# One wait less on GpSimd in the recurrence loop of a streaming encoder layer

## Chip, core and metric

The kernel runs on one core of a Trainium2 chip. The metric is the time of one execution on the device in microseconds. A profiled execution gives the trace, from which all rows below are read.

## What is computed

One inference step of a hybrid encoder layer, for a prompt of 1024 rows and a sample of 64 rows, in fp32. The part that matters here is the recurrent branch (RG-LRU), over 1024 channels in 8 blocks of 128:

```
u = hn @ w_in                       # xa, za, q, k, v, zb, iq, ik, iw
xa_c = causal_conv(xa, width 4)
r  = sigmoid(xa_c @ w_r + b_r);  gi = sigmoid(xa_c @ w_i + b_i)     # per block of 128 channels
a  = exp(-8 * r * softplus(-lambda))
b  = sqrt(1 - a^2) * gi * xa_c
h[t] = a[t] * h[t-1] + b[t]
ya = rms_norm(h, g_a) * silu(za)
```

Beside it stands a sparse attention: an indexer scores all keys, the best 256 (144 for the sample) of each row are kept, and softmax attention runs over these. Both branches are normalised, gated and projected by w_out.

## The kernel before

The five engines run written-out programs that are tied by semaphores; the order on each engine is fixed by hand. Activations lie with channels on the 128 partitions and 1092 columns (1024 prompt rows, 4 columns of padding, 64 sample rows). For fp32 accuracy each operand of a matmul is split into a rounded high part (ScalarE, names in _hi) and the rest (a subtraction on GpSimd or VectorE, names in _lo), and each product is three matmuls (L554 to L556).

After the indexer the kernel comes to a loop of 8 steps, one for each channel block. In a step

- TensorE projects the block's za and xa (72 matmuls each, 128x364), then multiplies the convolved block by the two gate matrices (18 matmuls on conv_hi and conv_lo), and adds 16 small matmuls for a gate vector of the layer.
- ScalarE reads the projections (silu_z, padded, gate_r, gate_i, L1084 and L1086), takes exponentials and roots (decay_t, mult), the first convolution tap (conv, L1206), rounds the convolved block (conv_hi, L1211) and the next weights (w_hi, L1069). Its read into silu_z waits for the y_a of the step before.
- VectorE does rounds of the top-k selection (MAX8, L1980, and MATCH_REPLACE8, L1984) on the score rows, and between them its part of the recurrence: the multiply L2014, the three further taps (L2006), the multiply L2023, the scan over positions (hidden, L2028), a copy of its last columns (lasts, L2030) and y_a (L2033). Then come the selection rounds over the other tiles.
- GpSimd does the low parts of the weights (w_lo, L876), of the gate matrices (gw_lo, L915) and of the convolved block (conv_lo, L919), the product gate_i * conv (L924), and the square of hidden and its running sum (L929, L931).
- SyncE's queue issues the transfers: the weight columns of later steps, and the store of y_a.

Steps 0 to 6 are a loop on each engine, step 7 is written out. The semaphore `lru` is counted up 7 times in a step by VectorE; the count i * 7 + 6 says that the scan of step i is done, and i * 7 + 8 that y_a of step i is done. On GpSimd, `square_hidden` waits for the first of these. In step 7 its order is gate_conv, scale_zb, split_w, square_hidden.

After the loop VectorE finishes the selection and turns the scores into masks (bias, L2092); the attention starts with VectorE's row maximum of the first masked logits (L2140), and TensorE goes on with the last projection beside it.

Of the kernel before, what the change touches and what calls it, by code (L numbers as in the profile page):

```python
# [235 lines left out]
def build(nc, a):  # L236
    def sem(name):
        return nc.alloc_semaphore(name)
# [251 lines left out]
    lru = sem("lru")  # L490
# [68 lines left out]
    with block:  # L559
# [304 lines left out]
        def _(pool):  # L864
# [8 lines left out]
            def split_w(j, slot, width=P):  # L873

                pool.wait_ge(w_hi_done, j + 1)
                pool.tensor_tensor(w_lo[:, slot, :, 0:width], w_raw[:, slot, :, 0:width],  # L876
                                   f32(w_hi[:, slot, :, 0:width]), ALU.subtract).then_inc(w_lo_done, 1)
# [35 lines left out]
            def split_gates(i):  # L913
                pool.wait_ge(gw_hi_done, i + 1)
                pool.tensor_tensor(gw_lo[:, :, :], gw_raw[:, :, :], f32(gw_hi[:, :, :]), ALU.subtract).then_inc(gw_lo_done, 1)  # L915

            def split_conv(i):
                pool.wait_ge(conv_hi_done, i + 1)
                pool.tensor_tensor(conv_lo[:, :], conv[:, :], f32(conv_hi[:, :]), ALU.subtract).then_inc(conv_lo_done, 1)  # L919

            def gate_conv(i):

                pool.wait_ge(set_read, i * 12 + (3 * S_LRU + 15))
                pool.tensor_tensor(gate_i[:, :], gate_i[:, :], conv[:, :], ALU.mult).then_inc(gated_u, 1)  # L924

            def square_hidden(i):

                pool.wait_ge(lru, i * 7 + 6)
                pool.tensor_tensor(mult[:, :], hidden[:, :], hidden[:, :], ALU.mult).then_inc(hsq_step, 1)  # L929
                pool.wait_ge(hsq_step, i * 2 + 2)  # L930
                pool.tensor_tensor(hsq[:, :], hsq[:, :], mult[:, :], ALU.add).then_inc(hsq_step, 1)  # L931
# [6 lines left out]
            with pool.Fori(0, 7) as i:  # L938
                gate_conv(i)
                split_gates(i + 1)  # L940

                pool.wait_ge(lru, i * 7 + 8)
                split_w(i * 2 + (J_LRU + 5), (J_LRU + 1) % 2)
                split_conv(i + 1)
                square_hidden(i)
                split_w(i * 2 + (J_LRU + 6), J_LRU % 2)
# [1309 lines left out]
```

## Time and profile before

| | |
|---|---|
| time, median of 3 runs | 1115.02 us (1114.59 to 1118.68) |
| time of the profiled execution | 1114.59 us |
| its span, first to last instruction | 1112.8 us |
| mean granted clock of TensorE | 0.981 of full |
| TensorE / VectorE / ScalarE / GpSimd busy | 94% / 75% / 45% / 34% of the span |

A row of a timeline has the start (us from the span's start), the duration (us), the engine (PE TensorE, DVE VectorE, ACT ScalarE, POOL GpSimd), the line, the operation, output and inputs with their shapes, the count, and in brackets the idle time before it with what ended it. Recorded matmuls overlap, so TensorE's busy time also covers small gaps. GpSimd's durations are less exact than the others'.

### The profile page before, as it was taken

The numbers are of one execution on the slowest core, as the hardware profiler recorded it, in microseconds if no ns is written. First come the engines' busy times: TensorE is split into PE (matmuls) and PEld (weight loads), VectorE is DVE, ScalarE is ACT, GpSimd is POOL, SyncE is SP. The second block draws the span as 40 slices with busy tenths as digits, with TensorE's granted clock in tenths as the row PEclk, the third lists the DMA queues.
The fourth block names the chain that finished last, engine by engine and source line by source line (L and its number), as shares of the span: only waits on it lengthen the run. The fifth ranks groups of instructions, "written<-read, shape, count | busy, mean of one in ns | idle before, by whom it ended". The sixth has DMA issues, their size and how long they took to land.

```text
span 1112.8 us, 16575 instructions
## 1 busy us (share of the span) xinstructions
PE 1042.3 (94%) x5914; PEld 935.0 (84%) x5914; DVE 839.2 (75%) x1643; ACT 497.5 (45%) x827; POOL 380.3 (34%) x247
## 2 busy tenths in 40 slices
PE   6989898999999999999999997989899899999995
PEld 3679766799999999999999996778788778888873
DVE  1577699999998899999999995667766646543345
ACT  4432365421122677777764235566655524111111
POOL 0122366421111355555557462144231332212120
PEclk9989899999999999999999998999999999999998
DMA  9612001133234122222223432233331337233221
GB/s 298 198 43 67 19 1 40 40 99 96 79 99 109 55 81 81 81 81 69 76 77 101 153 122 87 62 90 96 95 95 29 96 95 236 59 112 100 80 67 57
DMA packets 128280, 100.78 MB, mean 91 GB/s; under 512 B 12176, under 2 KB 119200, under 8 KB 128224
## 3 DMA queue, kind: packets, MB, share of 16 engines
q1 hardware_dynamic: 128224, 100.04, 30.3%
q8 instruction: 34, 0.56, 0.2%
q14 instruction: 22, 0.18, 0.0%
HBM read 74.04 MB, written 25.99 MB: 90 GB/s over the span
## 4 chain that ended last, share of the span: by engine, by line
PE 56%; DVE 23%; issue 13%; ACT 4%; DMA 1%; SPq 1%; POOL 1%; DVEq 0%; ACTq 0%
PE ps L554 16%; PE ps L556 15%; PE ps L555 15%; DVE scores L1984 6%; PE ps L1704 5%; DVE best L1980 5%; DVE hidden L2028 2%; DVE conv L2006 2%; PE ps L1439 2%; DVE scores L1944 1%; PE ps L1424 1%; DVE mult L2023 1%; DMA q_raw<-q_scratch 1%; PE ps L1534 1%; DMA x_in<-in_x_prompt 1%
## 5 line engine op out<-in xcount | busy, mean ns | idle before, releaser
L554 PE MATMUL ps<-h_hi,w_hi 128*128 128x364 f32 (+1 forms) x984 | 327.1, 332 | 4.8 <-DVE h_lo L1882 4.1
L555 PE MATMUL ps<-h_lo,w_hi 128*128 128x364 f32 (+1 forms) x984 | 325.5, 331 | 0.0
L556 PE MATMUL ps<-h_hi,w_lo 128*128 128x364 f32 (+1 forms) x984 | 325.2, 331 | 0.0
L876 POOL TENSOR_TENSOR w_lo<-w_raw,w_hi 128x1024 fp32r<-128x1024 f32 (+1 forms) x41 | 101.2, 2470 | 317.5 <-ACT w_hi L1069 235.3
L554 PEld LDWEIGHTS ps<-h_hi,w_hi 128*128 128x128 f32 (+1 forms) x984 | 185.8, 189 | 6.5 <-issue 4.2
L555 PEld LDWEIGHTS ps<-h_lo,w_hi 128*128 128x128 f32 (+1 forms) x984 | 186.1, 189 | 1.5
L556 PEld LDWEIGHTS ps<-h_hi,w_lo 128*128 128x128 f32 (+1 forms) x984 | 185.4, 188 | 0.7
L1984 DVE MATCH_REPLACE8 scores<-best,scores 128x512 f32<-128x512 f32 (+6 forms) x204 | 172.3, 857 | 0.0
L1980 DVE MAX8 best<-scores 128x8 f32<-128x512 f32 (+6 forms) x204 | 162.8, 860 | 1.8
L1084 ACT ACTIVATE stage<-ps 128x364 f32<-128x364 f32 (+1 forms) x66 | 29.8, 475 | 141.6 <-PE ps L556 133.7
L988 POOL TENSOR_TENSOR y_lo<-y_raw,y_hi 128x1024 fp32r<-128x1024 f32 (+1 forms) x18 | 41.3, 2295 | 142.3 <-ACT y_hi L1341 142.3
L2159 DVE TENSOR_TENSOR pt_lo<-ps,pt_hi 128x512 fp32r<-128x512 f32 (+2 forms) x82 | 53.5, 656 | 46.7 <-ACT pt_hi L1359 46.1
L1359 ACT ACTIVATE pt_hi<-ps 128x512 fp32r<-128x512 f32 (+2 forms) x82 | 46.4, 570 | 55.1 <-PE ps L1704 55.0
L1069 ACT ACTIVATE w_hi<-w_raw 128x1024 fp32r<-128x1024 f32 (+1 forms) x41 | 43.2, 1055 | 54.4 <-PE ps L556 51.9
L960 POOL TENSOR_TENSOR q_lo<-q_raw,q_hi 128x512 fp32r<-128x512 f32 (+1 forms) x18 | 21.9, 1216 | 132.9 <-ACT q_hi L1269 132.9
L2206 DVE SCALAR_TENSOR_TENSOR acc<-ps,rstd,acc 128x1024 f32<-128x1024 f32 (+1 forms) x9 | 11.5, 1282 | 70.7 <-PE ps L556 70.7
L1944 DVE SCALAR_TENSOR_TENSOR scores<-relu,iw,scores 128x384 f32<-128x384 f32 (+3 forms) x63 | 58.2, 967 | 4.6 <-ACT relu L1123 3.9
L554 PE MATMUL ps<-woa_hi,y_hi 128*128 128x512 f32 (+1 forms) x144 | 56.5, 392 | 1.7 <-DVE acc L2122 1.7
L554 PE MATMUL ps<-wob_hi,y_hi 128*128 128x512 f32 (+1 forms) x144 | 57.0, 396 | 0.0
L556 PE MATMUL ps<-wob_hi,y_lo 128*128 128x512 f32 (+1 forms) x144 | 56.9, 395 | 0.0
L555 PE MATMUL ps<-wob_lo,y_hi 128*128 128x512 f32 (+1 forms) x144 | 56.8, 395 | 0.0
L556 PE MATMUL ps<-woa_hi,y_lo 128*128 128x512 f32 (+1 forms) x144 | 56.1, 390 | 0.0
(246 smaller groups left out, 2078.0 us busy)
## 6 DMA issues: line engine op xcount, KB each, us to landing
w_raw<-in_w_in SPq DMA_DIRECT2D x40, 512.0 KB, 4.6
w_mod_raw<-in_w_mod SPq DMA_DIRECT2D x8, 1024.0 KB, 12.6
y_raw<-y_scratch SPq DMA_DIRECT2D x16, 512.0 KB, 4.3
wo_raw<-in_w_out SPq DMA_DIRECT2D x10, 512.0 KB, 4.9
q_scratch<-stage SPq DMA_DIRECT2D x8, 546.0 KB, 3.6
y_scratch<-y_a SPq DMA_DIRECT2D x8, 546.0 KB, 3.5
zb_scratch<-stage SPq DMA_DIRECT2D x8, 546.0 KB, 4.1
x_in<-in_x_prompt SPq DMA_DIRECT2D x8, 512.0 KB, 8.2
```

The lines of the kernel that those rows point to most:

```text
L554: nc.tensor.matmul(out, w_part_hi, x_hi, start=first, stop=False)
L555: nc.tensor.matmul(out, w_part_hi, x_lo, start=False, stop=False)
L556: return nc.tensor.matmul(out, w_part_lo, x_hi, start=False, stop=last)
L876: pool.tensor_tensor(w_lo[:, slot, :, 0:width], w_raw[:, slot, :, 0:width], f32(w_hi[:, slot, :, 0:width]), ALU.subtract).then_inc(w_lo_do ...
L988: pool.tensor_tensor(y_lo[:, e % 2, :, 0:rows_], y_raw[:, e % 2, :, 0:rows_], f32(y_hi[:, e % 2, :, 0:rows_]), ALU.subtract).then_inc(y_lo ...
L1069: nc.scalar.activation(w_hi[:, slot, :, 0:width], w_raw[:, slot, :, 0:width], ACT.Copy).then_inc(w_hi_done, 1)
L1359: nc.scalar.activation(pt_hi[0:kr, n % 2, 0:GROUP * rows_], ps[0:kr, 4 + n % 2, 0:GROUP * rows_], ACT.Copy).then_inc(pt_hi_done, 1)
L1704: x = nc.tensor.matmul(ps[0:kr, 4 + n % 2, rows_ * h:rows_ * (h + 1)], probs_of(u)[0:rows_, P * t:P * t + kr], diag_of(u)[0:rows_, 0:rows_ ...
L1944: x = V.scalar_tensor_tensor(out, relu[0:rows_, v % 3, 0:n], iw[0:rows_, i, h:h + 1], out, ALU.mult, ALU.add)
L1980: V.max(w[i][1], w[i][0]).then_inc(select, 1)
L1984: V.match_replace(w[i][0], w[i][1], w[i][0], TAKEN).then_inc(select, 1)
L2159: V.tensor_tensor(pt_lo[0:kr, n % 2, 0:GROUP * rows_], ps[0:kr, 4 + n % 2, 0:GROUP * rows_], f32(pt_hi[0:kr, n % 2, 0:GROUP * rows_]), ALU ...
```

## The change

One wait is taken out of GpSimd's loop. `split_w` (low part of a weight block) and `split_conv` (low part of the next step's convolved block) are otherwise as before, with their own waits for the rounded parts.

```diff
             with pool.Fori(0, 7) as i:
                 gate_conv(i)
                 split_gates(i + 1)
-
-                pool.wait_ge(lru, i * 7 + 8)
                 split_w(i * 2 + (J_LRU + 5), (J_LRU + 1) % 2)
                 split_conv(i + 1)
                 square_hidden(i)
```

## Rows read from the trace of the kernel before

**Rows 1.** The page's chain that ended last, shares of the span by engine.
```profile
PE 56%; DVE 23%; issue 13%; ACT 4%; DMA 1%; SPq 1%; POOL 1%; DVEq 0%; ACTq 0%
```

**Rows 2.** GpSimd's waits: us in total, times, longest.
```profile
POOL w_lo L876 <- DVE y_a L2033: 82.1, 7, 12.0
```

**Rows 3.** Busy time by engine in step 2: length, busy (x instructions), clock, DMA.
```profile
452.53:481.43 28.90, 28.90 (x180) 28.71 (x179) 27.82 (x49) 21.45 (x30) 15.09 (x7) 1.00 0.28 78
```

**Rows 4.** TensorE's timeline where the gate matmuls of step 3 begin.
```profile
463.24 0.33 PE L555 MATMUL ps<-h_lo,w_hi 128*128 128x364 f32 x1
463.41 0.33 PE L556 MATMUL ps<-h_hi,w_lo 128*128 128x364 f32 x1
463.63 0.43 PE L554 MATMUL ps<-conv_hi,gw_hi 128*128 128x364 f32 x1
```

**Rows 5.** VectorE's waits from 380 to 610 us, the longest.
```profile
DVE mult L2014 <- ACT mult L1243: 2.6, 1, 2.6
```

**Rows 6.** TensorE at the first row maximum, and the clock behind it.
```profile
672.37 0.69 PE L554 MATMUL ps<-k_hi,q_hi 128*128 128x384 f32 x1 [4.17 <-DVE small L2140]
...
672.37:677.20 4.83, 4.83 (x16) 4.83 (x17) 3.69 (x18) 3.69 (x10) 0.00 (x0) 0.50 0.01 2
```

**Rows 7.** ScalarE's timeline in step 2.
```profile
452.39 1.13 ACT L1211 ACTIVATE conv_hi<-conv 128x1092 fp32r<-128x1092 f32 x1 [2.80 <-DVE conv L2006]
...
454.83 1.06 ACT L1069 ACTIVATE w_hi<-w_raw 128x1024 fp32r<-128x1024 f32 x1
...
459.81 1.21 ACT L1084 ACTIVATE silu_z<-ps 128x364 f32<-128x364 f32 x3
...
463.77 0.48 ACT L1084 ACTIVATE padded<-ps 128x364 f32<-128x364 f32 x1 [1.89 <-PE ps L556]
```

**Rows 8.** GpSimd's timeline in step 2.
```profile
458.58 2.41 POOL L876 TENSOR_TENSOR w_lo<-w_raw,w_hi 128x1024 fp32r<-128x1024 f32 x1 [11.96 <-DVE y_a L2033]
460.94 2.56 POOL L919 TENSOR_TENSOR conv_lo<-conv,conv_hi 128x1092 fp32r<-128x1092 f32 x1
463.45 2.02 POOL L929 TENSOR_TENSOR mult<-hidden 128x1092 f32<-128x1092 f32 x1
465.54 2.54 POOL L931 TENSOR_TENSOR hsq<-hsq,mult 128x1092 f32<-128x1092 f32 x1
```

**Rows 9.** VectorE's timeline in step 2.
```profile
454.25 2.43 DVE L2028 TENSOR_TENSOR_SCAN hidden<-decay_t,mult 128x1092 f32<-128x1092 f32 x1
456.83 0.17 DVE L2030 COPY lasts<-hidden 128x2 f32 x1
457.06 1.35 DVE L2033 SCALAR_TENSOR_TENSOR y_a<-hidden,vec,silu_z 128x1092 f32<-128x1092 f32 x1
458.34 1.22 DVE L1980 MAX8 best<-scores 128x8 f32<-128x1024 f32 x1
```

**Rows 10.** VectorE's timeline in step 7.
```profile
596.21 2.43 DVE L2028 TENSOR_TENSOR_SCAN hidden<-decay_t,mult 128x1092 f32<-128x1092 f32 x1
598.68 2.17 DVE L2030 COPY lasts<-hidden 128x2 f32<-128x2 f32 x1
600.76 3.18 DVE L2033 SCALAR_TENSOR_TENSOR y_a<-hidden,vec,silu_z 128x1092 f32<-128x1092 f32 x1
603.88 1.22 DVE L1980 MAX8 best<-scores 128x8 f32<-128x1024 f32 x1
```

**Rows 11.** GpSimd's timeline in step 7.
```profile
597.51 3.31 POOL L876 TENSOR_TENSOR w_lo<-w_raw,w_hi 128x1024 fp32r<-128x1024 f32 x1 [5.38 <-ACT w_hi L1069]
600.78 2.00 POOL L929 TENSOR_TENSOR mult<-hidden 128x1092 f32<-128x1092 f32 x1
602.86 3.50 POOL L931 TENSOR_TENSOR hsq<-hsq,mult 128x1092 f32<-128x1092 f32 x1
```

**Rows 12.** GpSimd's gw_lo: in step 0, and all eight (busy us, mean ns).
```profile
388.42 1.60 POOL L915 TENSOR_TENSOR gw_lo<-gw_raw,gw_hi 128x256 fp32r<-128x256 f32 x1 [0.15 <-ACT gw_hi L1202]
...
L915 POOL TENSOR_TENSOR gw_lo<-gw_raw,gw_hi 128x256 fp32r<-128x256 f32 x8 | 6.8, 851 | 18.0 <-ACT gw_hi L1202 17.2
```

## The prediction, made before the changed kernel was run

> **What bounds the kernel now.** I began with the busy shares and the page's chain that ended last [rows 1]. TensorE is busy 94% of the span, which makes it the obvious bound, but the chain goes over VectorE too (23%, and most of the 13% called "issue" is the body of a VectorE instruction that runs on under the next one's start). So the stage with the edited loop had to be read by itself. The waits of the whole span show what the edit can touch: GpSimd stood 82.1 us in 7 waits for VectorE's y_a [rows 2], the wait that the diff removes. That is a large number, but an idle engine costs nothing by itself; what it is worth depends on who waits for GpSimd.
>
> The window from step 2's VectorE multiply to step 3's [rows 3] answers that. The step lasts 28.90 us, and in it TensorE is busy for all of it, VectorE for 27.8, ScalarE for 21.5 and GpSimd for 15.1. Two engines are full. TensorE's matmuls overlap, so "busy all the time" hides small gaps: those of a projection start 0.17 us apart, and the first on conv_hi starts 0.22 after its predecessor [rows 4], a gap of 0.05. VectorE is full in the stronger sense: its longest wait in the whole stage is 2.6 us, once, in step 0 [rows 5], the few others are of 1.2 us and less, and steps 1 to 6 have none at all. So in the loop VectorE's instruction list sets the period and TensorE follows with 0.05 us to spare. After the loop VectorE goes on with selection rounds and the masks, and TensorE then stands 4.17 us until VectorE's first row maximum is there [rows 6]. VectorE's time from step 0 to there is thus on the path one for one, and TensorE is 4.17 us ahead of it.
>
> **What the change does.** It removes 7 waits of GpSimd, one in each of steps 0 to 6; step 7 is written out and never had one. No instruction is added. GpSimd's order stays: split_w, split_conv, square_hidden, split_w. What moves is the time of the first split_w and of split_conv behind it. Without the wait, split_w starts when its other condition is met, the rounded weights w_hi: in step 2 those end at 454.83 + 1.06 = 455.89 [rows 7], where split_w started at 458.58 [rows 8]. It comes 2.69 us earlier. Both tensors are then ready 2.69 us earlier, if nothing else happens.
>
> But 455.89 lies inside VectorE's scan (454.25 to 456.68), with the small copy at 456.83 and y_a at 457.06 still to come [rows 9]. The old wait kept GpSimd still during exactly these three. What happens when it isn't still, the trace shows in step 7 [rows 10, 11]:
> - GpSimd's w_lo starts at 597.51, inside the scan (596.21 to 598.64), and takes 3.31 us instead of 2.41. It stands until the scan is about over and then runs its own length.
> - The copy of 2 elements takes 2.17 us instead of 0.17, and ends with w_lo (600.85 against 600.82).
> - y_a takes 3.18 instead of 1.35: GpSimd's next instruction, the square, started beside it at 600.78 and ran 2.00, its length in step 2 too [rows 8], and y_a ended 1.16 after it.
> - GpSimd's sum after that takes 3.50 instead of 2.54, and ends its own length after y_a.
> - MAX8 at 603.88 takes 1.22 beside GpSimd's sum, and 1.22 beside no GpSimd work at 458.34 [rows 9]: it isn't held.
>
> So these VectorE instructions and GpSimd's tensor_tensor exclude each other, whole instruction by whole instruction. The Trainium skill has the rule (SBUF — State Buffer, "Who interferes with whom"): a VectorE instruction with two SBUF inputs, or in a two-port mode, and a GpSimd instruction that reads SBUF take turns, and the loser blocks for the whole of it. By that rule alone a step would lose at most the whole of w_lo and of conv_lo, 2.41 + 2.56 = 4.97; the row of step 7 gives less, because part of w_lo's turn takes the place of gaps that are there now.
>
> The price of a step from the rows: from the scan's start to the MAX8 behind y_a, step 2 takes 458.34 - 454.25 = 4.09 us, and step 7 takes 603.88 - 596.21 = 7.67: 3.58 more. In steps 0 to 6 the instruction behind w_lo is not the square (2.01 on average of the two rows) but conv_lo (2.56 [rows 8]); its own wait, conv_hi, was met before w_hi ended. So y_a is held 0.55 longer: 4.13 us a step. The timing repeats itself in each step, since ScalarE's w_hi follows VectorE's last conv tap through the conv rounding [rows 7] and so lies at the same place of the scan however late VectorE is; step 0 has it too (w_hi ends 1.7 us behind the scan's start). 7 x 4.13 = 28.9 us.
>
> What the shift does to the others. Call the end of y_a T (458.41). ScalarE's silu_z read hangs on it (its three pieces start at T + 1.4 [rows 7], the first is read at about T + 1.9) and TensorE's conv matmuls need that read's bank; they start now at T + 5.2 [rows 4], so they can come 3.3 us closer to T before it binds. TensorE therefore loses about 0.8 us at the first held step and the full 4.1 at each later one, 25.6 in all, and is still ahead of VectorE. ScalarE's list behind y_a moves with T by 4.13 at most, and its own 1.89 us wait for TensorE in it [rows 7] absorbs part; VectorE's next need for it moves by the full 4.13, so no new wait comes there. GpSimd's square and sum follow y_a at once and are over at about T + 4.5 instead of T + 9.7. SP's queue holds the store of y_a and behind it two weight loads, of which the second no longer waits long for w_lo; they too move with T at most, as do those who wait for them. The 4.13 us are hidden under nothing, since VectorE is the engine without slack.
>
> Gains that I cost at nothing: conv_lo and w_lo ready earlier. TensorE's gap of 0.05 us a step would be worth 0.4 us in all, and only if TensorE were the bound.
>
> The sum against the profiled execution: span 1112.8 + 28.9 = 1141.7; its own time lies 1.8 above its span (1114.59), so 1143.5; and the median of the runs lies 0.4 above that execution. 1144 us, 2.6% slower.
>
> **Bounds of the step price.** From below, 3.58: step 7's excess as it stands, if conv_lo costs no more than the square; 7 x 3.58 = 25.1, time 1140. From above, both instructions in full, 4.97; 34.8, time 1150. I take 4.13, being nearest to a row with the same sequence.
>
> **Rivals.**
> - *y_a gets its turn before conv_lo.* Step 7's copy, which was waiting, went ahead of the square; if y_a is already waiting too, it goes at w_lo's end. That end lies 600.82 - 596.21 = 4.61 behind the scan's start, the MAX8 follows y_a's start by 1.28: 5.89 against 4.09, 1.8 a step, 12.6 in all: 1128. Against it: in step 7 y_a and the square started within 0.02 us and the square won, and inside the loop an address has to be computed between copy and y_a, which makes y_a later. Chance 0.15.
> - *Faster: GpSimd's list is the real chain of the step.* Then its 2.69 us come off every period: 7 x 2.69 = 18.8, time 1096. It decides if TensorE's start on conv_lo (463.63, only 0.13 after conv_lo ended) is what sets the period, and VectorE isn't held. For it speaks that 0.13; against it, TensorE's gap is worth 0.05 and VectorE waits for nobody. Chance 0.04.
> - *Nothing moves.* The step's instructions read their addresses from registers, where step 7's are constants; if only step 7's form excludes GpSimd, or w_lo starts after y_a anyway, the time stays 1115. Against it: in step 0, inside the loop, gw_lo took 1.60 us beside VectorE's multiply, where the other seven took (6.8 - 1.6) / 7 = 0.74 [rows 12]. Chance 0.06.
> - *TensorE becomes the bound through its clock.* TensorE will stand about 4 us in each step. After the 4.17 us at 668.2 the granted clock was 0.50 (1.2 GHz) for 4.83 us, and matmuls went 0.30 us apart instead of 0.17 [rows 6]: a loss of 2.2 us. A step of TensorE would be 28.9 + 2.2 = 31.1, under the new 33.0: hidden. It binds from a loss of 4.1 a step; three such stretches, 6.6, would give 2.5 x 7 = 17 more, 1161. Chance 0.07.
>
> The forecast has the remaining 0.68, its own range 1140 to 1150. The range of 8 in 10 must take in part of the first rival: 1128 to 1150. A measurement of this kernel tells about 0.5% (5.6 us) from no change. Slower by more than that: 0.68 + 0.15 + 0.07 = 0.90; within it 0.06; faster 0.04.
>
> **What the changed profile would show.** GpSimd's wait for y_a gone, its w_lo in steps 0 to 6 at about 3.1 us instead of 2.41, started 1.6 us behind the scan's start; VectorE's copy about 2.2 and y_a about 3.7 us in these steps; a step of 33.0 instead of 28.90; MAX8 unchanged; TensorE standing some 4 us ahead of the conv matmuls, with a lower granted clock behind it; TensorE's 4.17 us before the first row maximum grown to 7 or 8; everything from there to the end shifted, not stretched. Wrong it would be with y_a held less than 1 us (first rival), with the copy at 0.17 (third), or with TensorE never standing and the step above 33 (fourth).

## The result, and the profile after

The changed kernel takes 1141.85 us (median of 4, 1140.54 to 1143.45) against 1115.30 for the kernel before on the same chip, 26.6 us longer. The ratio of the means is 1.0233, 95% interval 1.0221 to 1.0246. 1144 was forecast. The profiled execution has a span of 1138.8 us, 26.0 above the 1112.8 of before.

GpSimd's waits (total, times, longest) first. The line of [rows 2] is gone, the wait for y_a with it; w_lo waits for the rounded weights alone:

```profile
POOL w_lo L876 <- ACT w_hi L1067: 327.8, 36, 42.5
```

VectorE's timeline in step 2 after the change, which answers to [rows 9] (lines below the edit are two lower):

```profile
461.46 2.43 DVE L2026 TENSOR_TENSOR_SCAN hidden<-decay_t,mult 128x1092 f32<-128x1092 f32 x1
464.03 2.08 DVE L2028 COPY lasts<-hidden 128x2 f32 x1
466.02 3.70 DVE L2031 SCALAR_TENSOR_TENSOR y_a<-hidden,vec,silu_z 128x1092 f32<-128x1092 f32 x1
469.65 1.22 DVE L1978 MAX8 best<-scores 128x8 f32<-128x1024 f32 x1
```

GpSimd's timeline of the same step, which answers to [rows 8]:

```profile
463.16 2.92 POOL L876 TENSOR_TENSOR w_lo<-w_raw,w_hi 128x1024 fp32r<-128x1024 f32 x1 [11.34 <-ACT w_hi L1067]
466.04 2.53 POOL L919 TENSOR_TENSOR conv_lo<-conv,conv_hi 128x1092 fp32r<-128x1092 f32 x1
468.53 3.06 POOL L929 TENSOR_TENSOR mult<-hidden 128x1092 f32<-128x1092 f32 x1
471.67 2.58 POOL L931 TENSOR_TENSOR hsq<-hsq,mult 128x1092 f32<-128x1092 f32 x1
```

Read the two side by side as one queue. w_lo is issued 1.70 us into the scan and takes 0.5 more than its 2.41: it stands until the scan is nearly over. The copy takes 2.08 for a work of 0.17 and ends with w_lo (466.11 and 466.08). y_a and conv_lo are then issued 0.02 us apart; conv_lo runs its own length, y_a takes 3.70 and ends 1.15 after it. The square is held in turn (3.06 for 2.01) until y_a is over. That y_a is held by conv_lo and not by something else is read from its end here; the experiments test it. MAX8 is 1.22 as before. From the scan's start to that MAX8 it is 8.19 us, where it was 4.09.

Two windows by engine (length, busy, clock, DMA), from one step's multiply to the next, which answer to [rows 3]:

```profile
459.51:492.50 32.99, 31.49 (x194) 31.19 (x193) 31.97 (x50) 21.31 (x29) 16.71 (x7) 1.00 0.25 69
492.50:525.50 33.00, 29.03 (x170) 28.72 (x170) 31.98 (x50) 21.31 (x29) 16.64 (x7) 0.95 0.24 69
```

The step has grown from 28.90 to 33.0. VectorE is as full as before (31.97 of 33.0, the same 1.0 us of gaps), only that 4.1 us of its "busy" are now time in which an instruction stands. TensorE's busy time has fallen below the step for the first time. TensorE's waits from 380 to 640 us, its gap in front of the gate matmuls of two successive steps, and its gap at the first row maximum (answering to [rows 4, 6]):

```profile
PE ps L554 <- ACT silu_z L1082: 17.5, 7, 4.0
...
471.64 0.44 PE L554 MATMUL ps<-conv_hi,gw_hi 128*128 128x364 f32 x1 [1.50 <-ACT silu_z L1082]
...
504.62 0.43 PE L554 MATMUL ps<-conv_hi,gw_hi 128*128 128x364 f32 x1 [3.97 <-ACT silu_z L1082]
...
698.97 0.69 PE L554 MATMUL ps<-k_hi,q_hi 128*128 128x384 f32 x1 [7.71 <-DVE small L2138]
```

TensorE now waits for silu_z, which waits for y_a: in gaps of 4.0 us and of 1.5 or 2.5 by turns. After a gap of 4 its granted clock falls for a while (0.90 is the mean of the step that begins at 426.51, and 0.50 of its stretch from 438 to 444), the matmuls take longer, and the next gap is that much shorter. None of it reaches VectorE.

Where the 26.0 us lie, added up along VectorE's path in the two profiles (all differences of starts read from timelines):

| stretch | before | after | difference |
|---|---|---|---|
| span's start to the scan of step 0 | 396.36 | 395.45 | -0.91 |
| scan of step 0 to scan of step 6 | 173.51 | 197.99 | +24.48 |
| scan of step 6 to the end of step 7's y_a | 34.07 | 37.19 | +3.12 |
| from there to the first row maximum | 67.80 | 67.72 | -0.08 |
| from there to the end | 441.06 | 440.45 | -0.61 |

### The profile page after: what moved, and what is told of

It reads as the page before. It is cut to its first block, busy times and chain, and to the rows that moved or that the text cites. A ratio compares the mean times of both kernels' runs of the same rounds, so it can differ in the third digit from the quotient of the medians.

```text
span 1138.8 us, 16568 instructions
## 1 busy us (share of the span) xinstructions
PE 1045.8 (92%) x5914; PEld 937.4 (82%) x5914; DVE 867.4 (76%) x1643; ACT 495.6 (44%) x827; POOL 391.9 (34%) x247
## 4 chain that ended last, share of the span: by engine, by line
PE 56%; DVE 24%; issue 13%; ACT 4%; DMA 1%; SPq 1%; POOL 1%; DVEq 0%; ACTq 0%
PE ps L554 16%; PE ps L555 15%; PE ps L556 15%; DVE scores L1982 6%; PE ps L1702 5%; DVE best L1978 4%; DVE y_a L2031 3%; DVE hidden L2026 2%; DVE conv L2004 2%; PE ps L1437 2%; DVE scores L1942 1%; PE ps L1422 1%; DVE mult L2021 1%; DVE mult L2012 1%; PE ps L1532 1%
## 5 line engine op out<-in xcount | busy, mean ns | idle before, releaser
L876 POOL TENSOR_TENSOR w_lo<-w_raw,w_hi 128x1024 fp32r<-128x1024 f32 (+1 forms) x41 | 106.2, 2591 | 327.8 <-ACT w_hi L1067 327.8
## 6 DMA issues: line engine op xcount, KB each, us to landing
w_mod_raw<-in_w_mod SPq DMA_DIRECT2D x8, 1024.0 KB, 12.3
```

## The experiments

Each run is compared with runs of the kernel before on the same chip; single runs of the kernel before lay between 1109.8 and 1120.2 on these chips, so the ratios with their intervals count and not the medians by themselves. Lengths inside a step repeat to a few hundredths of a us and tell more than the medians do.

### The two instructions apart

The changed kernel, with the wait put back behind split_w, so that only w_lo comes early:

```diff
             with pool.Fori(0, 7) as i:
                 gate_conv(i)
                 split_gates(i + 1)
                 split_w(i * 2 + (J_LRU + 5), (J_LRU + 1) % 2)
+                pool.wait_ge(lru, i * 7 + 8)
                 split_conv(i + 1)
```

> The wait on y_a stands between split_w and split_conv: w_lo may run beside VectorE's scan and copy, conv_lo only after y_a. Theory (whole instructions take turns): the copy is held for the rest of w_lo (about 2.1 us), y_a finds GpSimd quiet and takes 1.35, so a step costs 4.61 + 1.28 - 4.09 = 1.8 us more than before (1.9 with the copy's own length), the period is 30.8, and the time 1115 + 13 = 1128. Rival (the loss is in the conv_lo and w_lo that come too early for others, or in TensorE's clock): a loss not split in this way, so either about 1142 again or about 1115. Rival (y_a alone carries the loss because conv_lo holds it): 1115.

1126.2 us, ratio 1.0088 (1.0067 to 1.0110). VectorE's timeline in step 2:

```profile
456.62 2.43 DVE L2027 TENSOR_TENSOR_SCAN hidden<-decay_t,mult 128x1092 f32<-128x1092 f32 x1
459.19 2.07 DVE L2029 COPY lasts<-hidden 128x2 f32 x1
461.18 1.34 DVE L2032 SCALAR_TENSOR_TENSOR y_a<-hidden,vec,silu_z 128x1092 f32<-128x1092 f32 x1
462.45 1.22 DVE L1979 MAX8 best<-scores 128x8 f32<-128x1024 f32 x1
```

Scan to MAX8 5.83, so 1.74 more than before: that is w_lo's part, paid by the copy. The other 2.36 of the changed kernel's 4.10 are conv_lo's, paid by y_a. 7 x 1.74 = 12.2. Step 7 loses 1.0 less than in the kernel before, as in the changed kernel (see the last point on the prediction below), which leaves 11.1 from the scan of step 0 to the y_a of step 7; the ratio gives 9.8 (7.5 to 12.3).

### The order of three who want a turn

The kernel before, with its wait on the scan instead of y_a:

```diff
-                pool.wait_ge(lru, i * 7 + 8)
+                pool.wait_ge(lru, i * 7 + 6)
```

> The wait is on the scan (count i*7+6) instead of y_a. GpSimd can ask for w_lo some 0.15 to 0.2 us after the scan's end (it started 0.17 after y_a's end before), the copy is issued 0.15 after it. If the copy comes first it takes 0.17 and y_a, issued 0.23 later, finds w_lo running: it is held for all of w_lo. Then the two orders part. If a waiting y_a goes before conv_lo: 2.4 us a step, 1115 + 17 = 1132. If GpSimd's next instruction goes first although y_a waits: 5 us a step, about 1149. If w_lo comes before the copy: as in the changed kernel, 4.1 a step, 1142 to 1143.

1128.45 us, ratio 1.0115 (1.0088 to 1.0141). VectorE, then GpSimd, in step 2:

```profile
461.00 0.17 DVE L2030 COPY lasts<-hidden 128x2 f32 x1
461.24 3.35 DVE L2033 SCALAR_TENSOR_TENSOR y_a<-hidden,vec,silu_z 128x1092 f32<-128x1092 f32 x1
464.51 1.22 DVE L1980 MAX8 best<-scores 128x8 f32<-128x1024 f32 x1
```

```profile
461.03 2.40 POOL L876 TENSOR_TENSOR w_lo<-w_raw,w_hi 128x1024 fp32r<-128x1024 f32 x1 [12.23 <-DVE hidden L2028]
463.39 3.56 POOL L919 TENSOR_TENSOR conv_lo<-conv,conv_hi 128x1092 fp32r<-128x1092 f32 x1
```

Here y_a is issued 0.21 us after w_lo, while w_lo runs, and stands already when w_lo ends. It goes next: conv_lo takes 3.56 for 2.56, y_a ends 1.2 us behind w_lo. A step costs 6.08 - 4.09 = 1.99, the first of the outcomes written down, a little under its 2.4. Here the one who stands in line goes before the other engine's next instruction. So the changed kernel's order (conv_lo before y_a) needs another reason. The next run looks for it.

```diff
-                V.tensor_copy(lasts[:, 6:8, bass.ds(i, 1)],
-                              hidden[:, T_PROMPT - 1:TP:TP - T_PROMPT].unsqueeze(2)).then_inc(lru, 1)
+                V.tensor_copy(lasts[:, 6:7, bass.ds(i, 1)], hidden[:, T_PROMPT - 1:T_PROMPT].unsqueeze(2))
+                V.tensor_copy(lasts[:, 7:8, bass.ds(i, 1)], hidden[:, TP - 1:TP].unsqueeze(2)).then_inc(lru, 1)
```

(on the changed kernel, no wait)

> The changed kernel with the copy of 2 columns made as two copies of 1 column each. If a copy of one element needs one port only, it isn't held (0.17 each); y_a is then issued while w_lo runs and waits for it. As in the run with the wait on the scan, the order then shows: y_a before conv_lo, 1.9 us a step, 1128 to 1130; conv_lo before y_a, 4.1 a step or a little more, 1142 to 1143. If one-element copies are held too: 2.1 on the first, and as in the changed kernel.

1126.58 us, ratio 1.0099 (1.0074 to 1.0125), so by the two ratios 15 us less than the changed kernel, by making one copy into two. VectorE, then GpSimd, in step 2:

```profile
461.22 0.15 DVE L2028 COPY lasts<-hidden 128x1 f32 x1
461.34 0.15 DVE L2029 COPY lasts<-hidden 128x1 f32 x1
461.57 2.85 DVE L2031 SCALAR_TENSOR_TENSOR y_a<-hidden,vec,silu_z 128x1092 f32<-128x1092 f32 x1
464.36 1.22 DVE L1978 MAX8 best<-scores 128x8 f32<-128x1024 f32 x1
```

```profile
460.35 2.92 POOL L876 TENSOR_TENSOR w_lo<-w_raw,w_hi 128x1024 fp32r<-128x1024 f32 x1 [11.34 <-ACT w_hi L1067]
463.23 3.57 POOL L919 TENSOR_TENSOR conv_lo<-conv,conv_hi 128x1092 fp32r<-128x1092 f32 x1
```

w_lo starts as in the changed kernel, inside the scan. But a copy of one element isn't held, y_a stands in line while w_lo runs, and goes next. The step costs 5.72 - 4.09 = 1.63 instead of 4.10. This shows what sets the order in the changed kernel: the copy of 2 elements stands at the head of VectorE's queue and takes VectorE's turn at w_lo's end for 0.17 us of work, and y_a is only issued then, within 0.02 us of conv_lo. That copy costs the step 2.5 us. Why conv_lo wins such a tie isn't shown. By the records VectorE's instruction even starts 0.02 earlier (466.02 and 466.04), as y_a did before the square in step 7 [rows 10, 11], and GpSimd goes first both times. The Trainium skill has the condition for the mode in which a one-source VectorE instruction uses both ports (VectorE: DVE Perf Modes, "What auto-detection actually checks"): source and destination in SBUF, their outermost non-unit dimensions both even or equal. The copy of 2 elements meets it, and the trace agrees: it was held (2.08 us), while the copies of 1 element took 0.15.

The third run puts the wait of the kernel before on the copy:

```diff
-                pool.wait_ge(lru, i * 7 + 8)
+                pool.wait_ge(lru, i * 7 + 7)
```

> The wait is on the copy (count i*7+7). y_a is issued about 0.06 us after the copy's end, GpSimd's w_lo about 0.17 after it, so y_a is first. Theory: y_a takes its 1.35, w_lo is held and takes about 3.6 us instead of 2.41, VectorE loses nothing and the time is 1115 to 1116. Rival (any GpSimd work beside y_a slows it, whoever starts first): y_a over 2 us, 1120 or more.

1112.44 us, ratio 0.9984 (0.9954 to 1.0015): no difference from before. y_a is issued at 455.02 and GpSimd at 455.12, and GpSimd pays:

```profile
455.12 3.52 POOL L876 TENSOR_TENSOR w_lo<-w_raw,w_hi 128x1024 fp32r<-128x1024 f32 x1 [10.53 <-DVE lasts L2030]
```

y_a takes 1.35 or 1.36 in steps 0 to 6, and MAX8 comes 4.09 after the scan's start. A tenth of a us decides which engine stands, and GpSimd's standing costs nothing here.

### What excludes what

```diff
-            with pool.Fori(0, 7) as i:
+            for i in range(7):
...
-                split_w(i * 2 + (J_LRU + 5), (J_LRU + 1) % 2)
-                split_conv(i + 1)
+                pool.wait_ge(w_hi_done, i * 2 + (J_LRU + 6))
+                x = pool.memset(f32(w_lo[:, (J_LRU + 1) % 2, :, :]), 0.0)
+                x.then_inc(w_lo_done, 1)
+                pool.wait_ge(conv_hi_done, i + 2)
+                pool.memset(f32(conv_lo[:, :]), 0.0).then_inc(conv_lo_done, 1)
```

(on the changed kernel; it leaves the low parts of steps 0 to 6 out of the products, and GpSimd's loop is written out)

> The changed kernel (no wait), with w_lo and conv_lo of steps 0 to 6 filled with zeros by one GpSimd memset each (about 1.0 us, reads nothing) in place of the two subtractions; the low parts are left out of the products, and GpSimd's loop is written out. Theory by the Trainium skill (SBUF - State Buffer, Who interferes with whom): a two-input VectorE instruction excludes only GpSimd instructions that read, so neither the scan holds w_lo's memset nor is y_a held; only the copy could be held for a few tenths, if it uses both ports. VectorE loses under 0.5 us a step, period 28.9 to 29.4, 1112 to 1118. Rival (any GpSimd access excludes): the memsets take over 1.5 us and the time is 1122 or more.

1115.46 us, ratio 1.0002 (0.9982 to 1.0021). GpSimd, then VectorE, in step 2:

```profile
455.56 0.95 POOL L942 MEMSET w_lo<- 128x1024 f32 x1 [9.31 <-ACT w_hi L1070]
456.46 1.01 POOL L945 MEMSET conv_lo<- 128x1092 f32 x1
457.43 2.47 POOL L929 TENSOR_TENSOR mult<-hidden 128x1092 f32<-128x1092 f32 x1
```

```profile
453.88 2.43 DVE L2029 TENSOR_TENSOR_SCAN hidden<-decay_t,mult 128x1092 f32<-128x1092 f32 x1
456.45 1.04 DVE L2031 COPY lasts<-hidden 128x2 f32 x1
456.68 1.35 DVE L2034 SCALAR_TENSOR_TENSOR y_a<-hidden,vec,silu_z 128x1092 f32<-128x1092 f32 x1
```

The first memset starts 0.75 us before the scan's end and takes its 0.95 all the same, and y_a takes its 1.35 beside the second. The square, which reads, is held (2.47 for 2.01) until y_a ends. The copy is the exception: it ends with the second memset (457.49 and 457.47), though its record starts 0.01 before it. y_a, behind the copy, isn't held. The step stays at 4.09. The Trainium skill has this finer form of the rule (SBUF — State Buffer, "Who interferes with whom"): a VectorE instruction with two SBUF inputs contends with a GpSimd instruction that reads SBUF and not with one that only writes it, and one in a two-port mode contends with GpSimd. The trace agrees in both. The memsets also are shorter than the subtractions, so the run doesn't show what long writes would do.

### Is it VectorE's time and nothing else?

```diff
                 dve.wait_ge(lru, i * 7 + 6)
                 V.tensor_copy(lasts[:, 6:8, bass.ds(i, 1)],
                               hidden[:, T_PROMPT - 1:TP:TP - T_PROMPT].unsqueeze(2)).then_inc(lru, 1)
+                V.max(lasts_t[:, 0:8], hidden[0:64, 0:T_PROMPT])
+                V.max(lasts_t[:, 8:16], hidden[0:64, 0:T_PROMPT])
+                V.max(lasts_t[:, 16:24], hidden[0:64, 0:T_PROMPT])
+                V.max(lasts_t[:, 24:32], hidden[0:64, 0:T_PROMPT])
                 dve.wait_ge(ya_out, i * 16 + 1)
```

(on the kernel before, wait in place)

> The kernel before, wait in place, with four more MAX8 of 64x1024 (scratch output, results unused) ahead of y_a in each of the 8 steps. They read one tensor and don't exclude GpSimd: some 1.1 us each, 4.4 a step, no GpSimd instruction beside them. Theory (what a step loses is VectorE's time and nothing else): the period is 28.9 + 4.4 = 33.3 and the time 1115 + 8 x 4.4 = 1150. Rival (part of the changed kernel's loss comes from TensorE's or ScalarE's side): less than 8 x 4.4 is lost, since then VectorE has slack for it.

1151.53 us, ratio 1.0301 (1.0266 to 1.0335). Scan to MAX8 is 8.43 in steps 0 to 6, 4.34 more, and 8 x 4.34 = 34.7. From the scan of step 0 to the y_a of step 7 it is 34.5 longer, and the ratio gives 33.6 (29.7 to 37.4). A delay of VectorE without any contention costs the kernel its full length, as the changed kernel's 4.1 us a step do.

The next run leaves the wait out in steps 0 to 2 and keeps it in steps 3 to 6 (both loops have the same body otherwise):

```diff
-            with pool.Fori(0, 7) as i:
+            with pool.Fori(0, 3) as i:
...
+            with pool.Fori(3, 7) as i:
```

> The wait is left out in steps 0 to 2 alone and kept in steps 3 to 6. Theory (each step costs VectorE 4.12 us by itself): 3 x 4.12 = 12.4, no refund, 1127.5, with periods of 33.0 in the first three steps and 28.9 in the rest. Rival (TensorE's clock or its lost lead carries part): less than 12 because the first held step uses up a lead, or more than 13.

1128.98 us, ratio 1.0104 (1.0083 to 1.0126), 11.6 us (9.3 to 14.1) for three steps: in line with 12.3, and too wide to exclude the rival by itself. In its profile the first three steps have 8.20, 8.17 and 8.20 from scan to MAX8, the next four 4.09. But the periods of 28.9 that the theory wanted behind them aren't there. TensorE's gap in step 3, then two windows from scan to scan (steps 3 and 4):

```profile
503.39 0.67 PE L554 MATMUL ps<-conv_hi,gw_hi 128*128 128x364 f32 x1 [3.13 <-POOL conv_lo L919]
```

```profile
494.07:523.85 29.78, 26.65 (x150) 26.36 (x149) 28.21 (x50) 21.87 (x30) 15.95 (x7) 0.89 0.27 76
523.85:553.99 30.14, 30.14 (x189) 30.14 (x188) 28.19 (x50) 21.47 (x30) 16.02 (x7) 1.00 0.26 75
```

With the wait back, GpSimd's conv_lo comes behind y_a again, and TensorE has no lead left: it stands 3.13 us for conv_lo, its granted clock falls (0.89 in that step), and then it is TensorE that is full and VectorE that has wider gaps (28.19 of 30.14 busy). From the scan of step 0 to that of step 6 this profile is 14.4 us longer than before, where 3 x 4.1 = 12.3, so the rival's "more than 13" came about in it; how much of it the other executions had isn't shown. In the changed kernel the same stretch is 24.5 longer, 6 x 4.08, so there nothing comes on top: what TensorE loses stayed hidden while every step was held, and in this run's profile some 2 us came out when the holding stopped.

### Can step 7's loss be had back?

Step 7 of the kernel before loses 3.6 us in the same way [rows 10, 11]. The first trial puts the wait there:

```diff
             scale_zb(0)
+            pool.wait_ge(lru, 57)
             split_w(J_ZB + 3, (J_ZB + 3) % 2)
```

> The kernel before with the same wait in step 7 too, ahead of its split_w. Theory: step 7's copy and y_a go back to 0.17 and 1.35, so VectorE is 3.6 us earlier and the time 1111.5 (0.3% faster). Rival (TensorE takes over after the loop, or the later w_lo is missed): 1114 to 1116.

1114.1 us, ratio 0.9979 (0.9963 to 0.9995). Step 7 did get its time back (scan to MAX8 3.82 instead of 7.67), and in the profile VectorE then stood almost as long for something else, a wait that the kernel before doesn't have:

```profile
DVE k_lo L2075 <- ACT k_hi L1317: 3.7, 1, 3.7
```

By this profile the gain is given back at k_hi: the first row maximum comes 275.2 us behind the scan of step 0, where it was 275.4. So the 3.6 us that were expected didn't come through in it. By the ratio 2.3 us (0.6 to 4.1) stayed, and what carries them isn't shown.

Two runs then kept that wait and moved VectorE's k_lo behind all selection rounds, the second of them with GpSimd's scale_zb behind split_w too. A control, the third, does only the move of k_lo. The line that the three share:

```diff
-LAST_ROUNDS = 3
+LAST_ROUNDS = 0
```

> The kernel before with the wait in step 7 too, and VectorE's k_lo behind all selection rounds instead of ahead of the last three. With the wait in step 7 alone, VectorE stood 3.66 us for k_hi right ahead of k_lo, as much as step 7 had gained (3.6 to 3.8). Theory: that wait gave the gain back; with k_lo later VectorE finds k_hi ready and GpSimd's own k_lo done, so the gain comes through: 3.7 us, ratio 0.9967. Rival (something else takes over at the start of the attention): ratio 0.999 to 1.001.

> As the run before it, with GpSimd's scale_zb of step 7 behind split_w, so that it no longer runs beside VectorE's multiply (2.11 us instead of 1.28 in step 7 of the kernel before). Theory: 0.8 us more, 4.5 in all, ratio 0.996. Rival: the stored zb comes later and SyncE's queue stands on it, ratio 0.998 or more.

> The control: the kernel before with VectorE's k_lo behind all rounds and nothing else. In the kernel before VectorE came to k_lo without a wait and took 1.82 us, so nothing is to be gained: ratio 1.000, within 0.001.

1117.33 (ratio 1.0026, 1.0008 to 1.0043), 1116.85 (1.0019, 1.0000 to 1.0039) and 1119.01 (1.0035, 1.0021 to 1.0050). None of the three theories held, not even the control's. TensorE's timeline of the control shows where it stands:

```profile
672.51 0.66 PE L554 MATMUL ps<-k_hi,q_hi 128*128 128x384 f32 x1 [5.33 <-POOL q_lo L960]
```

SyncE's queue holds the first load of the queries until k_lo is done. k_lo started at 665.45 instead of 654.71, and the load was issued as it ended, at 667.3 instead of 660.1: that made the queries late. Against the control the two wins of step 7 do show (1.7 and 2.2 us by the medians).

The last run moves k_lo by one round only, with the wait and the order of the second:

```diff
-LAST_ROUNDS = 3
+LAST_ROUNDS = 2
...
-            scale_zb(0)
-            split_w(J_ZB + 3, (J_ZB + 3) % 2)
+            pool.wait_ge(lru, 57)
+            split_w(J_ZB + 3, (J_ZB + 3) % 2)
+            scale_zb(0)
```

> The kernel before with the wait in step 7 and scale_zb behind split_w, and VectorE's k_lo ahead of the last two selection rounds instead of the last three. With k_lo behind all rounds the query loads, which wait for it on SyncE's queue, came 6 to 11 us later and TensorE stood for q_lo; with three rounds behind it VectorE stood 3.66 us for k_hi. One round takes 3.58 us and fits in that wait; k_lo then ends at about 657 as before, so the queries aren't late. Theory: VectorE's 3.6 us of step 7 come through to the first row maximum, ratio 0.9967 (0.9955 to 0.998). Rival: VectorE reaches k_lo just behind GpSimd's own k_lo, is held some 3.5 us by it (3.54 in the run with the wait on the scan), and the ratio is 0.999 to 1.001.

1113.39 us, ratio 0.9974 (0.9953 to 0.9995): 2.9 us less than before (0.6 to 5.2), the lowest ratio of all these runs, though the intervals don't part it from the wait in step 7 alone. It lies inside the range of its theory. VectorE's waits from 598 to 680 us show how much of the gain is still given back:

```profile
DVE rstd L1800 <- ACT norm_q L1037: 1.6, 1, 1.6
DVE k_lo L2075 <- ACT k_hi L1317: 0.9, 1, 0.9
```

Step 7 is 4.66 us shorter (34.07 to 29.41 from scan 6 to y_a), the first row maximum comes 2.5 us earlier after scan 0, not the 3.6 that were expected. Its profiled span is only 1.0 lower, since the part behind the row maximum took 443.6 instead of 441.1; that part lay between 438.9 and 443.8 in the profiles of these kernels, so one profile doesn't settle a gain of 3 us.

## Where the prediction was right and where wrong, point by point

- *VectorE sets the step, TensorE follows with nothing to spare.* Shown: a VectorE delay without contention costs its full length, and VectorE still waits for nobody in steps 1 to 6.
- *w_lo is issued inside the scan, and the step loses what step 7 lost plus 0.55.* 4.13 was forecast, 4.09 to 4.13 measured from scan to MAX8 and 4.08 from scan to scan, with w_lo 2.92 (forecast 3.1), the copy 2.08 (2.2), y_a 3.70 (3.7), the step 33.0 (33.0).
- *The reason for conv_lo's place was half right.* The forecast held against the first rival that y_a is issued later because an address has to be computed. By the records it isn't later than conv_lo (466.02 and 466.04). What keeps it from standing in line is the held copy: with a copy that isn't held that very rival's order comes about, and at 1.63 a step nearly its price (1.8).
- *TensorE stands about 4 us a step.* It stands 3.96 to 3.97 in three of the steps, 1.5 and 2.5 between them, 0.5 at first and 1.2 at last: 17.5 us in 7 gaps, where 25.6 was worked out. That term left out what the fourth rival described, the fallen clock, which takes up part of the next gap: 2.5 us (3.96 to 1.50) where the rival had 2.2 (16 matmuls at 0.13 more are 2.1). It stayed hidden in the changed kernel, as the rival's bound said.
- *Everything behind the loop is shifted.* The gap before the first row maximum is 7.71 (7 to 8), the rest is within 0.7 us.
- *The sum, 28.9, was 2.3 to 2.9 too high.* The largest term that was mis-sized is step 7, taken as unchanged; the price of the seven steps was 0.3 too high together. Step 7 lost 1.0 less than before: its scale_zb ran beside VectorE's multiply before (2.11 us) and ended ahead of it after (1.28), 0.83 of the 1.0. Its w_lo now comes before the scan, which is held instead of the copy:

```profile
623.07 4.32 DVE L2026 TENSOR_TENSOR_SCAN hidden<-decay_t,mult 128x1092 f32<-128x1092 f32 x1
627.43 0.17 DVE L2028 COPY lasts<-hidden 128x2 f32<-128x2 f32 x1
627.51 3.12 DVE L2031 SCALAR_TENSOR_TENSOR y_a<-hidden,vec,silu_z 128x1092 f32<-128x1092 f32 x1
```

  The other 1.6 of the profile's difference lie ahead of the first scan (0.91) and behind step 7 (0.08 and 0.61), where the change does nothing; the first alone varied by over 3 us between the profiles (394.3 to 397.6), so this part belongs to the profile and not to the change.

The fourth rival's loss was real and hidden; the second and third did not come about, and the first only in the runs where y_a stood in line before w_lo's end.

## What to carry to other kernels

A wait that keeps an engine idle may be there to keep it off another engine's time and not for data: before taking it out, look at what runs on the other engine in the time that it frees, and find a place in the trace where the two meet already. Where VectorE and GpSimd share work, the engine on the critical path should be issued first; here a tenth of a us was enough. Look for a short copy ahead of the long instruction there: this one of 2 elements spent VectorE's turn. And an idle time that a change opens on another engine may be hidden only while the change is in force, as TensorE's was.

## What the runs showed of the hardware that had not been expected

- A copy of 2 elements (0.17 us of work) that stands for its turn kept the instruction behind it out of line, at 2.5 us a step. Two copies of 1 element took 0.15 each beside the same GpSimd subtraction.
- At the end of an instruction, one of the other engine that already stands goes before the next of the same engine (conv_lo 3.56 and 3.57 for 2.56). Where VectorE's record starts only 0.01 or 0.02 us ahead of GpSimd's, GpSimd went first in all three cases seen (the changed kernel, step 7 of the kernel before, the memset run).
- A GpSimd memset that started inside VectorE's scan took 0.95 us and beside y_a 1.01, so neither held the other; the copy of 2 elements was held to the second one's end (1.04), and y_a behind that copy was not.
- The scan with its two inputs is held by a GpSimd subtraction as y_a is: 4.32 us for 2.43 in step 7.
